# Layer norm's weight and offset on VectorE and later, the last MLP part block by block, core fillers in halves

## What was changed

- `ln2` leaves ScalarE and POOL. VectorE does it in two instructions for each tile, from `x` as it was before the normalisation. At a layer's end it moves behind the start of the next layer's mixer (attention projections, the attention core of layer 2, or the start of the filter stage before layer 3).
- The last MLP part runs up and dn block by block.
- Odd squares of "up" go from VectorE to ScalarE; the eviction of `hT` for a mixer after layer 0 goes wholly to ScalarE, and so does the last step of the mean's factor.
- Projection items and output halves placed between steps of the attention core come in two halves of four matmuls each, on more spots.
- At the start the context tiles of `x` are loaded only after the fourth modulation weight has landed.
- To make room, `pt` of layers 0 and 1 has four buffers in place of five, and one table load is issued later.

```diff
-    def pool_ln2(self, i, which, pair, last):
-        for t in pair:
-            p.wait_ge(self.a_ln.at("x", i, which, t))
-            p.h.tensor_tensor(self.x[:, t, :], self.x[:, t, :], self.lnbc[0][:, 0, :], ALU.mult)
-        for t in pair:
-            p.wait_ge(self.p_ln.at("xg", i, which, t))
-            p.h.tensor_tensor(self.x[:, t, :], self.x[:, t, :], self.lnbc[0][:, 1, :], ALU.add)
...
+    def dve_ln2(self, what, i, which, pair, t, last):
...
+        dve.h.scalar_tensor_tensor(x, x, mv[:, q, 0:1], ln[:, 0, :], ALU.subtract, ALU.mult)
+        dve.wait_ge(self.d_ln.now())
+        dve.h.scalar_tensor_tensor(x, x, mv[:, q, 2:3], ln[:, 1, :], ALU.mult, ALU.add)
...
     def dve_ln1(self, what, i, which, pair, last):
-        dve.wait_ge(self.a_ln.at("rs", *key))
-        dve.h.scalar_tensor_tensor(mv[:, :, 3:4], mv[:, :, 0:1], -1.0, mv[:, :, 2:3], ALU.mult, ALU.mult)
+        dve.wait_ge(ev("mv", pair[1]))
+        dve.h.tensor_scalar_mul(mv[:, :, 3:4], mv[:, :, 0:1], -1.0)
...
     def act_up(self, *item):
+        if mb % 2 == 0:
+            return
+        self.act.h.activation(self.uT[kc * 3 + tb][:], r, AF.Square)
...
     def plan_mlp(self, i):
+            for b in ORDER:
+                plan += up(0, b) + up(1, b)
+                for pair in (TILES[b][0:2], TILES[b][2:4]):
+                    for t in pair:
+                        plan += dn(t)
                     self.put(("ln1", i, 1, pair, last))
-                    plan.append(("ln2", i, 1, pair, last))
+                    if last:
+                        plan += [("ln2", i, 1, pair, t, last) for t in pair]
...
     def plan_attn(self, kind, i):
-            plan += groups(v(0) + self.cache(kind, i, 0) + q(0, 1))
+            plan += groups(self.mix(v(0) + self.cache(kind, i, 0) + q(0, 1), old))
...
     def plan_core(self, kind, i, segs):
-            spots = [j for j in mine[:max(1, len(mine) - 3)] if steps[j][4] or (steps[j][3] % 3 == 1)]
+            spots = mine[:max(1, len(mine) - 2)]
+            fill = [piece for group in fill for piece in self.pieces(group)]
...
                 for b in ORDER:
+                    if b == 0:
+                        s.wait_ge(self.sig("w_full6").at("ada", 0, 3))
...
-        put("da", "pt", 5, 65536, [128, 1024], BF16)
+        put("da", "pt", 4, 65536, [128, 1024], BF16)
```

More of the change, by code:

```diff
@@ L409, in plan_filters @@
         plan.append(("f_setup",))
+        plan += [item for g in self.old_ln2(3) for item in g]
         for Ln in (256, 1024):
@@ L473, in cache, with old_ln2, mix @@
         return groups + [[("qkT", kind, i, 1, "ck", 1024 + 512 * g, 8 + j)] for j in range(2)]
+    def old_ln2(self, i):
+        return [[("ln2", i - 1, 1, pair, t, False)] for pair in PAIRS for t in pair] if i else []
+    @staticmethod
+    def mix(groups, more):
+        out = []
+        for n, g in enumerate(groups):
+            out += [g] + more[n * len(more) // len(groups):(n + 1) * len(more) // len(groups)]
+        return out
     def out_blocks(self, kind, i, blk):
@@ L478, in out_blocks @@
         for pair in (TILES[blk][0:2], TILES[blk][2:4]):
[L479 removed]
+            for t in pair:
+                groups += [[("wo", kind, i, t, 0)], [("wo", kind, i, t, 1), ("res", i, 0, 0, t)]]
             groups.append([("ln1", i, 0, pair, False)])
@@ L587, in plan_core, with pieces @@
         plan.append(("banks", 0, 8))
+    @staticmethod
+    def pieces(group):
+        head = group[0] if group else None
+        if head and head[0] in ("qkv", "pj", "wo"):
+            return [[("half", head)], group]
+        return [group]
     def finish(self, kind, i, blk, unit):
@@ L631, in plan_mlp @@
         for fb in range(4):
+            up = lambda cc, tb: [("up", i, fb, cc, tb, mb) for mb in range(4)]
+            dn = lambda t: [("dn", i, fb, t), ("res", i, 1, fb, t)]
             if fb:
                 plan += [self.w("w1", i, 2 * fb + cc) for cc in range(2)] + [self.w("w2", i, fb, hf) for hf in range(2)]
+            ahead = [("ada", i + 1, j) for j in ((0, 1), (2,), (3,), ())[fb] if i + 1 < self.n_layers]
             if fb == 0:
-                order = [(cc, tb) for tbs in ((1, 2), (0,)) for cc in range(2) for tb in tbs]
-            else:
-                order = [(cc, tb) for cc in range(2) for tb in ORDER]
@@ L638, in plan_mlp @@
[L638 to L646, removed]
+                for n, (cc, tb) in enumerate([(cc, tb) for tbs in ((1, 2), (0,)) for cc in range(2) for tb in tbs]):
+                    if n == 4:
+                        self.flush_hT()
+                    plan += up(cc, tb)
+                    if n in (1, 3):
+                        plan.append(("ada", i, 10 + n // 2))
+                    plan += [("ln2", i, 0, PAIRS[n], t, False) for t in PAIRS[n]]
+            elif fb < 3:
+                for cc in range(2):
+                    for tb in ORDER:
+                        plan += up(cc, tb)
@@ L647, in plan_mlp @@
             if fb == 1:
                 plan.append(("lnb", i, 1))
[L649 to L655, removed]
-                for t in pair:
-                    plan += [("dn", i, fb, t), ("res", i, 1, fb, t)]
-                if fb == 3:
+            if fb < 3:
+                plan += [self.w(*a) for a in ahead]
+                for b in ORDER:
+                    for t in TILES[b]:
+                        plan += dn(t)
+                plan += ahead
+                continue
@@ L659, in plan_mlp @@
+            self.wnext, self.wn = 1, 3
+            self.first = self.first_weights(i + 1)
+            plan += self.first
+            for b in ORDER:
+                plan += up(0, b) + up(1, b)
+                for pair in (TILES[b][0:2], TILES[b][2:4]):
+                    for t in pair:
+                        plan += dn(t)
                     self.put(("ln1", i, 1, pair, last))
-                    plan.append(("ln2", i, 1, pair, last))
-            plan += ahead
+                    if last:
+                        plan += [("ln2", i, 1, pair, t, last) for t in pair]
@@ L697, in plan_hyena @@
             for lt in range(ntile):
-                plan += [("wo", "hy", i, t0 + lt), ("res", i, 0, 0, t0 + lt)]
+                plan += [("wo", "hy", i, t0 + lt, hf) for hf in range(2)] + [("res", i, 0, 0, t0 + lt)]
                 if lt % 2:
@@ L835, in assign, with assign_item, assign_mixer @@
                 self.LNB.claim(key)
[L836 to L844, removed]
-                self.REG.claim(key)
-            else:
-                core = self.assign_mixer(item, what, key, core)
-    def assign_mixer(self, item, what, key, core):
+            elif what == "enter":
+                self.REG.claim(key)
+            elif what == "half":
+                self.begun.add(item[1])
+                self.assign_item(item[1], *item[1])
+            elif item not in self.begun:
+                self.assign_item(item, *item)
+    def assign_item(self, item, what, *key):
+        if what == "ada":
+            self.bank(item)
+            if item[2] // 2 in (2, 5):
+                self.bank(item + (1,))
+                self.GB.claim(item)
+        elif what == "hT":
+            for h in range(2):
+                self.bank(item + (h,))
+            for t in range(2):
+                self.HT.claim((item[1], item[2], 2 * item[3] + t), 2 * item[3] + t)
+        elif what == "wo":
+            self.bank(item)
+        elif what == "dn":
+            for hf in range(2):
+                self.bank(item + (hf,))
+        elif what == "up":
+            i, fb, cc, tb, mb = key
+            self.bank(item)
+            self.R32.claim(item)
+            self.UT.claim((i, fb, cc * 4 + mb, tb), (cc * 4 + mb) * 3 + tb)
+        else:
+            self.assign_mixer(item, what, key)
+    def assign_mixer(self, item, what, key):
         if what == "a_setup":
@@ L1024, in sp_program @@
                 self.sp_states(item)
[L1025 to L1028, removed]
+            elif what == "ln2" and item[5]:
+                t = item[4]
+                s.wait_ge(self.d_ln.at("x", item[1], item[2], t))
+                self.sp_load("st_y", d["y"][t * 128:(t + 1) * 128, :], self.x[:, t, :], t)
             elif what == "enter":
@@ L1133, in pe_group @@
         n = len(pairs)
-        for j, (l, r) in enumerate(pairs):
+        lo, hi = (0, n // 2) if self.part == 1 else (n // 2, n) if self.part == 2 else (0, n)
+        for j, (l, r) in list(enumerate(pairs))[lo:hi]:
             ins = self.pe.h.matmul(out, lhsT=l, rhs=r, start=(start and j == 0), stop=(stop and j == n - 1))
-        ins.then_inc(*self.mm.up(*key))
+        if hi == n:
+            ins.then_inc(*self.mm.up(*key))
     def pe_transposes(self, bank, srcs, *key):
@@ L1149, in pe_program @@
         for item in self.plan:
-            if item[0] in do:
-                do[item[0]](*item)
+            what = item[1][0] if item[0] == "half" else item[0]
+            if what in do:
```

(64 more changed lines are left out.)

114 lines of the change are left out of this document (47 added, 67 removed).

## The computation

```python
hp = modulate(xp, mod_p[0], mod_p[1]); hs = modulate(xs, mod_s[0], mod_s[1])
...  # op, os_ = mixer(hp, hs)
xp = layer_norm(DN_ALPHA * xp + mod_p[2] * op, ln_g[i, 0], ln_b[i, 0])
xs = layer_norm(DN_ALPHA * xs + mod_s[2] * os_, ln_g[i, 0], ln_b[i, 0])
fp = jnp.square(jax.nn.relu(modulate(xp, mod_p[3], mod_p[4]) @ w1[i])) @ w2[i]
...  # the same for xs
xp = layer_norm(DN_ALPHA * xp + mod_p[5] * fp, ln_g[i, 1], ln_b[i, 1])
xs = layer_norm(DN_ALPHA * xs + mod_s[5] * fs, ln_g[i, 1], ln_b[i, 1])
```

## Baseline

| | |
|---|---|
| median of 3 runs | 4483.33 us (4470.1 to 4601.98) |
| profiled execution | 4466.13 us |
| its span, slowest core | 4465.1 us (cores 4424.6 to 4465.1) |
| PE busy | 3319.7 us, 74% |
| DVE busy | 2283.2 us, 51% |
| ACT busy | 1491.8 us, 33% |
| POOL busy | 709.8 us, 16% |
| the chain of waits | PE 51%, DVE 14%, DMA 13%, issue 12%, ACT 9%, POOL 1% |

### One profiled run, no edit

How to read it: one execution, slowest core, us unless ns; L and a number is a source line. 1 busy time by engine, 2 the same in 40 slices (tenths; PEclk the granted TensorE clock), 3 DMA queues, 4 the chain that set the end, 5 groups by cost and what they waited for, 6 DMA issues and landing times.

```text
span 4465.1 us, 53153 instructions; the slowest of 8 cores (4424.6 to 4465.1 us)
## 1 busy us (share of the span) xinstructions
PE 3319.7 (74%) x17701; PEld 1509.4 (34%) x17988; DVE 2283.2 (51%) x3853; ACT 1491.8 (33%) x2354; POOL 709.8 (16%) x483
## 2 busy tenths in 40 slices
PE   3777669995766789946666699749867887455997
PEld 2444334442222334422222344313333333232443
DVE  2542675564434565653324666623324555655655
ACT  3565432133444421245655311433320101222212
POOL 0000033014000150130000420400000000114204
PEclk9898889997878889968887899957688888677998
DMA  7225147402464346011120481021263334455701
GB/s 140 40 41 106 20 72 110 70 10 38 78 117 77 60 75 105 4 28 29 31 50 1 72 130 32 1 89 58 74 126 104 113 109 100 84 98 91 114 10 57
DMA packets 248413, 308.50 MB, mean 69 GB/s; under 512 B 16018, under 2 KB 217779, under 8 KB 248148
## 3 DMA queue, kind: packets, MB, share of 16 engines
q0 software_dynamic: 202224, 239.26, 32.5%
q1 hardware_dynamic: 45924, 65.82, 4.7%
HBM read 471.40 MB, written 26.21 MB: 111 GB/s over the span
## 4 chain that ended last, share of the span: by engine, by line
PE 51%; DVE 14%; DMA 13%; issue 12%; ACT 9%; POOL 1%; DVEq 0%; ACTq 0%; SPq 0%; another core or an unknown queue 0%; POOLq 0%
PE psall L1135 44%; DMA ringx<-mlp_w 2%; PE psall L1278 2%; DMA ring<-hy_w_in 2%; DVE uT L2128 2%; PE psall L1324 2%; ACT pt_gq L1652 2%; DVE lnst L2113 1%; PE psall L1313 1%; DMA ring<-SmT 1%; DVE x L2101 1%; PE psall L1326 1%; DMA ringx<-ada_w 1%; ACT pt_da L1652 1%; DMA ring<-Sm 1%
## 5 line engine op out<-in xcount | busy, mean ns | idle before, releaser
L1135 PE MATMUL psall<-hT,ringx 128*128 128x512 bf16 x2348 | 529.4, 385 | 94.3 <-DVE hT L1917 60.9
L2128 DVE TENSOR_TENSOR uT<-r 128x512 bf16<-128x512 f32 x384 | 363.9, 958 | 399.9 <-ACT r L1703 399.9
L1703 ACT ACTIVATE r<-psall 128x512 f32<-128x512 f32 x384 | 227.9, 596 | 993.2 <-PE psall L1135 912.5
L2095 DVE TENSOR_TENSOR psall<-psall,gate_bc 128x512 f32<-128x512 f32 x480 | 326.2, 693 | 251.6 <-PE psall L1135 250.8
L1135 PE MATMUL psall<-hT,ring 128*128 128x512 bf16 (+1 forms) x1787 | 380.6, 373 | 64.7 <-DVE x L2101 37.1
L1135 PE MATMUL psall<-ring,hT 128*128 128x512 bf16 x1375 | 381.4, 426 | 53.4 <-DVE x L2101 9.3
L1135 PE MATMUL psall<-ringx,uT 128*128 128x512 bf16 x1783 | 401.1, 381 | 12.5 <-DVE x L2101 9.6
L1135 PEld LDWEIGHTS psall<-hT,ringx 128*128 128x128 bf16 x2400 | 236.9, 99 | 380.7 <-issue 107.9
L967 POOL TENSOR_TENSOR x<-x,lnbc 128x1024 f32<-128x1024 f32 x96 | 236.0, 2478 | 509.4 <-ACT x L1695 509.4
L2101 DVE TENSOR_TENSOR x<-psall,x 128x512 f32<-128x512 f32 x480 | 306.5, 679 | 0.0
L1135 PE MATMUL psall<-ring,uT 128*128 128x512 bf16 x1225 | 274.9, 379 | 1.2
(11 more groups left out here) (215 smaller groups left out, 4373.7 us busy)
## 6 DMA issues: line engine op xcount, KB each, us to landing
ringx<-mlp_w POOLq DMA_DIRECT2D x44, 1024.0 KB, 27.2
ring<-ada_w POOLq DMA_DIRECT2D x31, 1024.0 KB, 11.4
ring<-mlp_w POOLq DMA_DIRECT2D x20, 1024.0 KB, 37.6
ring<-hy_w_in POOLq DMA_DIRECT2D x18, 1024.0 KB, 10.1
ringx<-ada_w POOLq DMA_DIRECT2D x17, 1024.0 KB, 28.8
ring<-da_w_qkv POOLq DMA_DIRECT2D x12, 1024.0 KB, 11.6
ring<-na_w_qkv POOLq DMA_DIRECT2D x12, 1024.0 KB, 10.3
ring<-Cm POOLq DMA_DIRECT2D x12, 1024.0 KB, 7.1
```

Source lines behind the costliest of these rows:

```text
L1135: ins = self.pe.h.matmul(out, lhsT=l, rhs=r, start=(start and j == 0), stop=(stop and j == n - 1))
L1703: self.act.h.activation(self.r32[self.R32.of(item)][:], self.PS[b], AF.Relu).then_inc(*self.a_out.up(*item))
L2095: dve.h.tensor_tensor(o, o, self.gate_bc[:, g, hf * 512:(hf + 1) * 512], ALU.mult).then_inc(*self.d_ln.up("mul", i, which, fb, t, hf))
L2128: self.dve.h.tensor_tensor(self.uT[kc * 3 + tb][:], r, r, ALU.mult).then_inc(*self.d_out.up("uT", i, fb, kc, tb))
```

## A guess before measuring

The prediction took TensorE to bound the MLP parts, with the gain at the seams. Its terms, 84 + 32 + 40 + 8 + 15 - 25 = 154 us off 4470, gave about 4315 us, range 4230 to 4400 us.

## Timing with the edit

Faster: a run takes 1.4% less time than it did.

The changed kernel is faster by 1.4%: ratio 0.9858, 95% interval 0.9816 to 0.9901, from three executions of it (4407.92 to 4416.62 us) and two of the kernel before (4470.1 and 4483.33 us). Its profiled execution took 4415.26 us with a span of 4414.2 us, where the kernel before had 4466.13 and 4465.1 us. (Medians were 4460.54 and 4542.65 us; they include executions in which one die ran at a lower clock, and the ratio leaves those out.) The forecast was 4315 us with a range of 4230 to 4400 us.

What follows compares the result with a forecast made beforehand.

Steps and rivals of the forecast that it cites:

- the three seams: Seams after layers 0 to 2: without GpSimd's work and with the last part block by block, 28 us each, 84 us.
- the end of the kernel: Kernel's end, TensorE busy 22.6 of 56 us: the tail becomes one block's norm on VectorE, some 20 us, giving 32 us.
- the starts of the MLPs: Start of each layer's MLP: weight loads GpSimd issues only after the norm's work no longer come late, 40 us for all four.
- the later context loads: At the kernel's start: loading the context tiles of x later gives about 8 us.
- the fillers: In the attention cores: halving the projection and output items placed between steps gives some 15 us.
- The 25 us charged against the change: Cost of VectorE's added work ahead of the filter stage, four score buffers and ScalarE's longer evictions: 25 us.
- TensorE bounds the MLP parts: Inside the MLP parts TensorE bounds the kernel and the change leaves its matmuls alone; the gain lies at the seams.
- The reading that VectorE is shut out while GpSimd works: End of layer 0: a two-element VectorE instruction stands for some 34 us beside GpSimd's multiplies and adds, stopping TensorE.

## Afterwards

### Why the forecast was wrong

The kernel was forecast to take 4315 us, 154 us less, and gained 1.4%, with a profiled execution of 4415.26 us. The direction was right; three terms of the sum were not. **The main cause of the gain that came is the sharing of the MLP's squares between VectorE and ScalarE: put alone into the kernel before, it took 40.0 us off the mean span of the eight cores, where the whole change takes 47.5** (averaged over more executions, 47 and some 62 us). The first MLP part of each layer went from 110 to 98 us. The change also took some 54 us off two seams (a seam goes from a layer's last MLP part to the next layer's mixer), and gave nearly as much back: 26 us in layer 0's attention, 15 at the kernel's end, and at the seam before the filters the twelve tiles used up what had been won.

Term by term, as means of eight cores: the three seams gave 50.0 us for 84, the end of the kernel -15.5 for 32, the starts of the MLPs 44.9 for 40, the later context loads -3.3 for 8, and the attention cores with what follows them, for which the fillers were to give 15, -25.4. Filters and Hyena took 3.3 us more. The 25 us charged against the change have no stretch of their own: what they stand for is inside the seams and the cores. The forecast also held that TensorE bounds the MLP parts; in the first part of each layer it was VectorE's squares.

**The step on the end of the kernel failed outright.** It said that block by block with the norm on VectorE gives 32 us there. The last part to the end took 128.9 us in place of 113.4. VectorE runs its items in plan order, so the weight and offset of a block stand in front of the squares of the next, and TensorE waits for those. The chain of the changed kernel shows it (start, us, what):

```profile
4326.69 1.30 DVE x L2174
4328.08 1.28 DVE x L2176
4329.36 1.21 DVE x L2174
4330.72 1.14 issue
4331.86 0.69 DVE uT L2187
...
4336.53 0.60 ACT r L1740
4337.21 0.64 ACT uT L1746
4337.98 8.42 PE psall L1164 x32
```

The same in the changed kernel by stretch, TensorE first, VectorE third:

```profile
4300.00:4320.00 20.00, 19.89 (x93) 9.04 (x94) 14.84 (x23) 0.51 (x2) 0.00 (x0) 1.00 0.12 47
4320.00:4340.00 20.00, 9.45 (x39) 3.96 (x39) 13.52 (x20) 7.07 (x14) 0.00 (x0) 0.76 0.15 60
4340.00:4360.00 20.00, 19.89 (x90) 9.02 (x91) 15.59 (x24) 0.51 (x2) 0.00 (x0) 0.98 0.13 53
4360.00:4380.00 20.00, 9.59 (x39) 3.88 (x38) 12.78 (x19) 7.08 (x14) 0.00 (x0) 0.79 0.13 53
```

TensorE and VectorE take turns: neither is full, and TensorE idles 10 of every 40 us. The profile names ScalarE's `uT` as the releaser of those waits, but ScalarE's relu had itself waited for a square of VectorE. With each block's weight and offset between the next block's up items, the part took 114.5 us. That is 14 us of the turn-taking back. The old order does not help: with up for all twelve tiles first and the rest as changed, the part took 129.6 us, though no square stands behind a weight and offset there. VectorE then has the norm of all twelve tiles to do behind the up items, and its busy time in the part is 84.8 us where it was 67.6 in the kernel before (core 0). With weight and offset on GpSimd, in block order, it took 125.0 us, 11.6 more than the kernel before. So neither half of the step, the block order or the move to VectorE, gave anything at the end, and the forecast did not add up VectorE's load for this part.

**The step on the three seams (84 us, 28 each) was right at one and wrong at another.** They gave 40.1, 14.2 and -4.3 us. At the end of layer 0 the mechanism was the forecast's: VectorE stands still beside GpSimd's work, its residual adds come late, and TensorE waits. The kernel before:

```profile
1031.74 4.54 PE L1135 MATMUL psall<-hT,ring 128*128 128x512 bf16 x13 [35.48 <-DVE x L2101]
```

In the changed kernel this wait is gone. At the last the forecast had seen the danger, twelve tiles in front of VectorE's work for the filters, but put it into a common charge of 25 us together with the score buffers and the evictions. By itself this work is what went wrong at this seam: with it out of the way the seam takes 128.1 us, 21.7 less than in the kernel before. Groups of the changed kernel from 2804 to 2882 us:

```profile
L2176 DVE SCALAR_TENSOR_TENSOR x<-x,lnmv,lnbc 128x1024 f32<-128x1024 f32 x12 | 15.4, 1285 | 1.3
L2174 DVE SCALAR_TENSOR_TENSOR x<-x,lnmv,lnbc 128x1024 f32<-128x1024 f32 x12 | 15.3, 1278 | 0.5 <-ACT lnmv L1720 0.5
...
L1164 PE MATMUL psall<-h1T,hw 64*64 64x256 f32 x2 | 1.1, 644 | 34.5 <-ACT h1T L1759 34.5
```

VectorE works 30.7 us on the tiles and TensorE waits 34.5 us for the filter network's first layer. Spread among the filters' transforms, the same work cost nothing (325.2 and 326.2 us there) and 26.0 us came back. The block order, which the forecast gave credit for the seams, had no part in their gain: with the old order in the changed kernel they were 17 us shorter in all. Of layer 0's 40.1 us, 21.7 were lost again with weight and offset back on GpSimd at the changed kernel's places: TensorE then waited 31.87 us for the load of layer 1's cached keys, which GpSimd issues behind its norm work, and 14.3 us in the changed kernel. The 35.5 us wait for the residual adds did not come back with it, so the new places and the block order remove it whatever the engine; which of the two does was not separated. The gain of 14.2 us at the second seam was hardly touched by the engine (193.5 us with GpSimd, 192.5 without), and its cause was not separated.

**The step on the fillers (15 us gained, and nothing charged) failed.** Attention cores with what follows them took 1435.3 us over three layers in place of 1409.9. With the fillers whole (eight matmuls) and on the old spots, the rest as changed, they took 1411.9. Layer 0 bears it: 504.8 us in the changed kernel, 481.3 with whole fillers, 478.3 before. In its core TensorE was busy 340.8 of 462 us in the changed kernel, 323.4 of 441 before, for no more matmuls, and the granted clock was 0.85 where it was 0.89; idle time is 121 and 118 us. With the whole fillers it was 329.9 of 449 us at 0.89. The means of the eight cores say the same: TensorE was busy for 340.1, 328.3 and 328.5 us in the changed kernel, before, and with whole fillers, and idle for 113.3, 110.0 and 112.8. The changed kernel's core 0, then core 4 with whole fillers:

```profile
144.00:606.00 462.00, 340.81 (x2941) 189.25 (x2986) 216.35 (x567) 242.86 (x359) 15.73 (x19) 0.85 0.30 49
```

```profile
149.00:598.00 449.00, 329.85 (x3016) 183.96 (x3016) 225.41 (x587) 245.60 (x370) 15.71 (x19) 0.89 0.33 51
```

So the finer fillers did not take idle time away in this layer, and the matmuls ran at a lower clock. Why the clock was lower there stays open. In all three layers another 10 us moved from the core to the stretch behind it (40.0, 35.6 and 35.6 us became 51.1, 46.3 and 45.6), and with whole fillers it moved back.

**The step on the starts of the MLPs (40 us) had the size and missed the mechanism.** They gave 44.9 us. The forecast took them for weight loads that GpSimd issued late. With GpSimd's norm work and its loads left as they were and only the squares shared, they gave 46.3 us. The wait that counted was that of ScalarE's relus for VectorE's squares: 24 squares of 1753 ns beside GpSimd's work, where one takes 692 ns; with twelve of them left to VectorE the relus of layer 1's first part waited 5.7 us for them in place of 19.8. With the squares shared, GpSimd's work in that part costs about nothing (99.4 us on average with it, 99.2 without). Whether taking GpSimd away would have done as much with the squares left whole was not run. So 40 us forecast and 44.9 us measured agree by luck.

**The reading that VectorE is shut out while GpSimd works was right.** The forecast took it from the 34 us of a two-element instruction. The Trainium skill says so too, "SBUF — State Buffer", section "SBUF: two separate sides": VectorE and GpSimd share one pair of ports as an exclusive lock, which VectorE needs in a two-port mode, or with two inputs in SBUF against a GpSimd instruction that reads SBUF. The traces agree in kind: a square, with two inputs in SBUF, took 1753 ns beside GpSimd's work and 692 without it, while a `tensor_tensor` with one input in PSUM took 693 and 694 ns in the kernels with and without. By that section the pair is held for one instruction; the two-element one was held up through fourteen of GpSimd's in a row, which goes further. But the forecast spread it over all three seams alike. The long instruction occurs once in the kernel, at layer 0's end, and what VectorE lost elsewhere lay mostly in the 96 squares of the four first MLP parts, some 1.06 us each.

**The later context loads (8 us)** gave nothing: the first exponential came 3.3 us later than before.

### What to carry to other kernels

Work moved to another engine is to be placed in that engine's own order, not only off the critical path: ask which of its instructions stand behind it and who waits for those. Here 31 us of VectorE cost 26 us in front of the filters and nothing between their transforms. When two engines slow each other, count the short instructions in the slowed stretch as well as the long one that catches the eye: sharing the squares took 40.0 us off the kernel before, and having weight and offset on VectorE and not on GpSimd was worth some 18 us to the changed kernel. And of a change in many parts each part wants a run of its own: the block order cost the seams 17 us and the finer fillers cost layer 0 some 23 us, inside a change that was faster as a whole.

### What the runs showed of the hardware

- VectorE was not shut out for one GpSimd instruction only. Its two-element instruction waited through fourteen of GpSimd's in a row. GpSimd in the kernel before, beside the 34.26 us of VectorE from 995.54 us on:

```profile
992.98 4.66 POOL L967 TENSOR_TENSOR x<-x,lnbc 128x1024 f32<-128x1024 f32 x2
997.60 4.62 POOL L970 TENSOR_TENSOR x<-x,lnbc 128x1024 f32<-128x1024 f32 x2
...
1025.15 4.62 POOL L970 TENSOR_TENSOR x<-x,lnbc 128x1024 f32<-128x1024 f32 x2
1033.54 4.68 POOL L967 TENSOR_TENSOR x<-x,lnbc 128x1024 f32<-128x1024 f32 x2 [3.77 <-ACT x L1695]
```

VectorE's instruction ended at 1029.80 us, when GpSimd's run ended for want of input. In the first MLP parts a square beside GpSimd took 2.85 us at most, about one GpSimd instruction of 2.6 us. What makes the difference was not tried. The backlog itself came from GpSimd's queue: it had stood for 129.16 us before a weight load, with the norm work behind it.
- A one-operand `tensor_scalar` of two float32 elements was shut out as long as the two-operand form (35.74 and 34.26 us). With GpSimd silent it took 0.17 us on average.
- Statistics instructions of 512 float32 elements from SBUF (one input) took 674 to 681 ns on average on every core of the kernels read for it, and 695 ns at most, with or without GpSimd at work.
